# Two mixing layers of a hybrid decoder on one core: a new order of work on TensorE, ScalarE and VectorE

## The chip, the cores and the metric

The kernel runs on one core of one Trainium2 chip. Its time is the device time of one execution in microseconds (us); the median of several executions counts. Engines are named as in the profile: PE is TensorE (matmuls and transposes), DVE is VectorE, ACT is ScalarE, POOL is GpSimd, SP is the engine that issues the weight transfers (DMA).

## The reference, cut to what matters

Two layers on 256 tokens of width 1024. Each layer mixes tokens by three head groups that share one projection, then attends to a memory, then applies a feed-forward network (dense in layer 0, two of eight experts in layer 1).

```python
h = rms_norm(x, mix_norm_g[i])
u = h @ w_in[i]
u_conv, z, xbc, dt_raw, q, k, v, q_idx, k_idx, w_idx = parts
y_conv = conformer_conv(u_conv, ...)      # 31 taps, layer norm, silu, 256x256
y_ssd = ssd_mixer(z, xbc, dt_raw, ...)    # 4-tap conv of xbc, silu, chunks of 128
y_att = dsa_attention(q, k, v, q_idx, k_idx, w_idx, ...)
x = x + concat(y_conv, y_ssd, y_att) @ w_out[i]
x = x + memory_cross_attention(rms_norm(x, ..), rms_norm(mem, ..), ...)
x = x + (swiglu(...) if i % 2 == 0 else moe_swiglu(...))
```

`dsa_attention` scores the keys with eight index heads, keeps the 64 best keys of each query (top-k), and does a softmax attention over those. `ssd_mixer` needs `exp` of differences of a running sum of decays: with a mask it forms one 128x128 factor for each head and chunk.

## The kernel before

All arithmetic of the mixing is in float32. 256 tokens are two tiles (`tt` = 0, 1) of 128; the normed input is kept transposed in `HT`. The weights of a mixing layer come as 16 items of 1.5 MB into 8 slots of `W`. SP issues them strictly in the order of `ORDER`: place n goes into slot n % 8, and the load at place n + 8 first waits until PE has done its last read of the item at place n (`released`).

```python
                    if item >= WSLOTS:
                        done, k = released[item - WSLOTS]
                        sp.wait_ge(*done(L, k))
```

Items 0 to 3 hold the columns of the conv group and of `xbc` (`tile_pair(at)` computes tiles at and at + 1; tile t lies in item t // 3, so `tile_pair(6)` and half of `tile_pair(8)` read item 2), items 4 to 7 the columns of q, k, v, the index heads and dt (`u_item(item, tt)`), items 8 and 9 those of z (`z_half(tt)`), 10 and 11 the memory's keys and values (`mem_kv`), 12 to 15 the output projections.

Each engine runs a program written out by hand, in its order, with semaphores between them. PE writes its results in turn to four banks PA, which ACT empties, and to four banks PV, which DVE empties. `a_full`/`a_free` and `v_full`/`v_free` count the groups; the n-th group may be written when group n - 4 has been taken, and the taker must take the groups in PE's order. So a new order on PE is a new order on ACT and DVE, and the constants `A_...` name the group numbers that DVE waits for.

A mixing layer before the change runs, on PE: `tile_pair` 8 and 10 (the 31-tap convolution's input, which DVE then works on for some 24 us), u items 6, 7 and 4, index transposes, u item 5 and the index scores, `tile_pair` 0, 2, 4 and last 6, transposes of q and k, `z_half(0)`, attention logits, `z_half(1)`, transposes of `XC`, the decay sums (`TA`, bank by bank), attention values, the SSD products, the pointwise convolution, the memory's transposes and `mem_kv`, the transposes of y, and the output projection `w_out` (L469 into PV). DVE: 31 taps, index rotation, index scores (`add_scores`, L1574 to L1578), top-k (L1600 to L1618), the norm and rotation of q and k (L1623 to L1517), `TA` (L1634), the four-tap convolution of the xbc tiles (L1653, L1655), softmax, and the SSD products. ACT has the copies out of PA and all exponentials and silus; it loads a table when it changes between them.

`head_squares` is DVE's square and sum over heads. `softmax_in`, `softmax_exp` and `softmax_out` are the three steps of a softmax on DVE, ACT and DVE. `p_transposes` and `weighted_values` make the attention's output from the probabilities. `a_taken()` is a wait of PE until ACT has taken the last group. The memory input `H` is fetched by a transfer that ACT issues after the decay exponentials.

Of the kernel before, what the change touches and what calls it, by code (L numbers as in the profile page):

```python
# [34 lines left out]
P = 128  # L35
# [105 lines left out]
def trunk_kernel(nc, x_in, mem_in, pos_in, cols_in, rows_in, ffn_g_in, router_in, wmix, wffn, out):  # L141
    with ExitStack() as ctx:
# [272 lines left out]
        def pe_layer(pe, L):  # L415
# [190 lines left out]
            pe.wait_ge(*a_ready(L, 2))  # L606
            for tt in range(NT):
                for half in range(2):
                    bank = a_bank()
                    hs = slice(half * 4, half * 4 + 4)  # L610
                    pe.matmul(bank[:, :], ones[:, :], TA[:, tt, hs, :], start=True, stop=False)
                    pe.matmul(bank[:, :], ident_b[:, :], neg_ssd[:, :].unsqueeze(1).to_broadcast([P, 4, P]),
                              start=False, stop=True).then_inc(*a_full.up())
# [23 lines left out]

            pe.wait_ge(*xdd_ready(L, 1))
            pe.wait_ge(*a_free(L, b_group))
            bank = a_bank()  # L640
            for g in range(2):
                last = pe.matmul(bank[:, g * SEQ:(g + 1) * SEQ], btok[:, g, :], xdd[:, g * SEQ:(g + 1) * SEQ],
                                 start=True, stop=True)
            last.then_inc(*a_full.up())
            a_taken()
            bank = v_bank()
            for g in range(2):
                last = pe.matmul(bank[:, g * SEQ:(g + 1) * SEQ], XC[:, 6 + g, P:2 * P], st[:, g, :],
                                 start=True, stop=True)
            last.then_inc(*v_full.up())  # L650
# [9 lines left out]

            pe.wait_ge(*mem_ready(L, NT))
            transposes(list(range(KT)), lambda c, tt: H[:, tt, c * P:(c + 1) * P])
            a_taken()
# [7 lines left out]
            for tt in range(NT):  # L671
                mem_kv(tt)
            released[10] = released[11] = a_full, na[0]

# [385 lines left out]
        def act_layer(act, L):  # L1060
# [84 lines left out]
            def take_u(item):  # L1145

                width = WIDE if item < 7 else U_N - 3 * WIDE
                c0 = (item - 4) * WIDE
                return c0, width
# [14 lines left out]
            for item in (6, 7, 4):  # L1164
                c0, width = take_u(item)
                for tt in range(NT):
                    copy_group(U[:, tt, c0:c0 + width], group()[:, 0:width])
# [9 lines left out]
            c0, width = take_u(5)  # L1177
            copy_group(U[:, 0, c0:c0 + width], group()[:, 0:width])
# [5 lines left out]
            for n in range(4):  # L1184
                take_scores(n)
            copy_group(U[:, 1, c0:c0 + width], group()[:, 0:width])
            for n in range(4, 6):
                take_scores(n)
            copy_group(XR[:, 0:2, 3:3 + SEQ], pair_of(group()))
            for n in range(6, 8):  # L1190
                take_scores(n)
            act.wait_ge(*qk_ss(L, 1))
            rstd(2, 16, HD, qk_rstd)
            for at in range(2, KT, 2):
                copy_group(XR[:, at:at + 2, 3:3 + SEQ], pair_of(group()))
            for at in (0, 2):
                copy_group(qkT[:, at:at + 2, :], pair_of(group()))
# [5 lines left out]
            for tt in range(NT):  # L1203
                act.activation(Z[:, tt, :], group()[:, :], ACT.Silu).then_inc(*a_free.up())
# [855 lines left out]
```

## Time and profile before

| what | value |
|---|---|
| time, median of 3 runs | 1514.9 us (1514.9 to 1516.19) |
| the profiled execution's own time | 1508.93 us |
| its span, first to last instruction | 1506.8 us |
| PE busy | 1393.6 us, 92% of the span |
| DVE, ACT, POOL busy | 1025.6, 852.1, 30.8 us |
| chain that ended last | PE 83%, ACT 7%, DVE 5%, issue 2%, DMA 2% |

The profile is one execution. A busy time is summed over instructions; an idle time stands with what ended it. In the chain that ended last the profile goes back from the last instruction, at each step to what released it. The mixing of layer 0 up to the output projection lies at 13.5 to 173.9 us of the span, that of layer 1 at 444.3 to 611.7; the rest is memory attention and the feed-forward networks.

### The profile page before, as it was taken

The numbers are of one execution on the slowest core, as the hardware profiler recorded it, in microseconds if no ns is written. First come the engines' busy times: TensorE is split into PE (matmuls) and PEld (weight loads), VectorE is DVE, ScalarE is ACT, GpSimd is POOL, SyncE is SP. The second block draws the span as 40 slices with busy tenths as digits, with TensorE's granted clock in tenths as the row PEclk, the third lists the DMA queues.
The fourth block names the chain that finished last, engine by engine and source line by source line (L and its number), as shares of the span: only waits on it lengthen the run. The fifth ranks groups of instructions, "written<-read, shape, count | busy, mean of one in ns | idle before, by whom it ended". The sixth has DMA issues, their size and how long they took to land.

```text
span 1506.8 us, 22910 instructions
## 1 busy us (share of the span) xinstructions
PE 1393.6 (92%) x8814; PEld 1185.3 (79%) x8814; DVE 1025.6 (68%) x1539; ACT 852.1 (57%) x1295; POOL 30.8 (2%) x68
## 2 busy tenths in 40 slices
PE   7978978999989978977999999999999999999996
PEld 5666656999977756647888888888888888898885
DVE  3784234445437663145888888888888898888887
ACT  3214245344432224153777777777777877777775
POOL 1000000000000000000000000000000000000000
PEclk9999998999999987996999999999999999999998
DMA  9027322445640082313898998989989989899893
GB/s 368 0 105 300 126 84 88 165 172 186 233 167 1 1 344 103 149 36 123 317 380 337 375 389 309 367 354 368 386 315 371 402 296 376 348 373 387 309 368 141
DMA packets 37421, 377.41 MB, mean 250 GB/s; under 512 B 4560, under 2 KB 4832, under 8 KB 7680
## 3 DMA queue, kind: packets, MB, share of 16 engines
q1 hardware_dynamic: 33696, 365.97, 62.3%
q0 software_dynamic: 2416, 8.54, 2.3%
q10 hardware_dynamic: 1264, 2.29, 0.5%
q8 instruction: 31, 0.51, 0.1%
q14 instruction: 14, 0.11, 0.0%
HBM read 371.53 MB, written 5.24 MB: 250 GB/s over the span
## 4 chain that ended last, share of the span: by engine, by line
PE 83%; ACT 7%; DVE 5%; issue 2%; DMA 2%; ACTq 0%; POOLq 0%; DVEq 0%; POOL 0%
PE PA L469 13%; PE PA L776 13%; PE PA L778 13%; PE PA L777 13%; PE PA L803 6%; PE PA L799 6%; PE PA L800 6%; PE PV L469 4%; DVE cacc L1529 3%; ACT FB_R L1078 2%; PE PV L894 1%; DMA W<-wmix_dram 1%; ACT HT L1078 1%; PE PA L531 1%; PE PV L634 1%
## 5 line engine op out<-in xcount | busy, mean ns | idle before, releaser
L1483 DVE TENSOR_TENSOR W_R<-W,FB_R 128x2048 fp32r<-128x2048 f32 (+1 forms) x399 | 699.8, 1756 | 128.6 <-ACT FB_R L1078 128.0
L1078 ACT ACTIVATE FB_R<-W 128x2048 fp32r<-128x2048 f32 (+1 forms) x399 | 591.2, 1482 | 7.6 <-PE PV L803 7.4
L776 PE MATMUL PA<-FB_R,HT_R 128*96 128x256 f32 x1408 | 404.8, 288 | 2.9 <-DVE HT_R L1483 2.9
L778 PE MATMUL PA<-FB_R,HT_R 128*96 128x256 f32 x1408 | 394.8, 280 | 0.0
L777 PE MATMUL PA<-W_R,HT_R 128*96 128x256 f32 x1408 | 394.3, 280 | 0.0
L776 PEld LDWEIGHTS PA<-FB_R,HT_R 128*96 128x96 f32 x1408 | 228.2, 162 | 13.7 <-issue 3.0
L777 PEld LDWEIGHTS PA<-W_R,HT_R 128*96 128x96 f32 x1408 | 228.3, 162 | 10.6
L778 PEld LDWEIGHTS PA<-FB_R,HT_R 128*96 128x96 f32 x1408 | 227.8, 162 | 0.0
L469 PE MATMUL PA<-W,HT 128*128 128x384 f32 (+3 forms) x576 | 150.1, 420 | 27.6 <-issue 18.6
L799 PE MATMUL PA<-FB_R,U_R 128*96 128x512 f32 (+1 forms) x396 | 156.4, 395 | 8.1 <-ACT U_R L1078 8.1
L469 PEld LDWEIGHTS PA<-W,HT 128*128 128x128 f32 x576 | 100.2, 194 | 74.7 <-issue 23.7
L800 PE MATMUL PA<-W_R,U_R 128*96 128x512 f32 (+1 forms) x396 | 155.1, 392 | 0.0
L1316 ACT ACTIVATE U<-PA 96x128 f32<-96x128 f32 (+1 forms) x198 | 56.6, 286 | 136.5 <-PE PA L778 136.5
L803 PE MATMUL PA<-FB_R,U_R 128*96 128x512 f32 (+1 forms) x396 | 125.7, 399 | 7.2 <-DVE U_R L1483 6.7
L1078 ACT ACTIVATE U_R<-PV 128x96 fp32r<-128x96 f32 x176 | 43.9, 249 | 138.4 <-PE PV L894 138.4
L1772 DVE TENSOR_TENSOR U<-U,PA 96x128 f32<-96x128 f32 (+1 forms) x198 | 58.0, 293 | 76.7 <-ACT U L1316 76.7
L776 PE MATMUL PA<-H_R,FB_R 128*128 128x256 f32 x352 | 99.8, 284 | 2.5 <-DVE HT_R L1483 2.5
L778 PE MATMUL PA<-H_R,W_R 128*128 128x256 f32 x352 | 100.4, 285 | 0.0
L777 PE MATMUL PA<-HT_R,FB_R 128*128 128x256 f32 x352 | 100.4, 285 | 0.0
L803 PEld LDWEIGHTS PA<-FB_R,U_R 128*96 128x96 f32 (+1 forms) x396 | 63.0, 164 | 41.3 <-DVE U_R L1483 18.2
L469 PE MATMUL PA<-HT,W 128*128 128x256 f32 x384 | 88.3, 391 | 3.3 <-ACT HT L1078 2.4
L469 PEld LDWEIGHTS PA<-HT,W 128*128 128x128 f32 x384 | 74.7, 196 | 15.8 <-ACT HT L1078 2.7
(304 smaller groups left out, 1430.1 us busy)
## 6 DMA issues: line engine op xcount, KB each, us to landing
W<-wffn_dram SPq DMA_DIRECT2D x200, 1536.0 KB, 8.7
W<-wmix_dram SPq DMA_DIRECT2D x32, 1536.0 KB, 14.5
H<-mem_dram ACTq DMA_DIRECT2D x2, 1024.0 KB, 6.6
X<-x_dram SPq DMA_DIRECT2D x2, 512.0 KB, 4.4
normed_rows<-H POOLq DMA_DIRECT2D x1, 1024.0 KB, 10.9
out_dram<-X POOLq DMA_DIRECT2D x1, 1024.0 KB, 12.6
H<-normed_rows,next_tok POOLq DMA_INDIRECT x8, 11.2
out_dram<-Z,this_tok POOLq DMA_INDIRECT x8, 8.7
```

Source lines behind the costliest of these rows:

```text
L469: last = pe.matmul(dst, lhsT, rhs, start=(i == 0), stop=(i == len(pairs) - 1))
L776: pe.matmul(dst, a_high, b_high, start=start, stop=False, skip_group_check=True)
L777: pe.matmul(dst, a_high, b_low, start=False, stop=False, skip_group_check=True)
L778: return pe.matmul(dst, a_low, b_high, start=False, stop=stop, skip_group_check=True)
L799: pe.matmul(bank, high(i), wh[:, half[i]], start=(t == 0), stop=False, skip_group_check=True)
L800: pe.matmul(bank, high(i), wl[:, half[i]], start=False, stop=False, skip_group_check=True)
L803: last = pe.matmul(bank, low(i), wh[:, half[i]], start=False, stop=(t == FT - 1), skip_group_check=True)
L1078: return act.activation(dst, src, ACT.Copy, scale=scale)
L1316: act.activation(dst[:, t % 2, :], GU[t % 2][0:dst.shape[0], 0:n], ACT.Silu) \
L1483: return v.tensor_tensor(dst, whole, high, ALU.subtract)
L1529: ins = v.scalar_tensor_tensor(out=cacc[:, j, :], in0=x, scalar=w, in1=cacc[:, j, :], op0=ALU.mult, op1=ALU.add)
L1772: v.tensor_tensor(dst[:, i, :], src[:, i, :], GU[i][0:dst.shape[0], n:2 * n], ALU.mult) \
```

## The change

It reorders the mixing layers on all three engines and in the load order; the arithmetic is the same. Items 0 and 1 are loaded ahead of items 4 and 5. On PE the xbc tiles come early (`tile_pair` 6 and 0 ahead of the index transposes, 2 and 4 around the first index scores), and u items 4 and 5 come after the index scores, with the decay sums between them. `z_half(0)`, the `XC` transposes, the q and k transposes, the logits and `z_half(1)` follow. The probabilities' transposes and the attention values go behind the memory's transposes, around `mem_kv(0)` and `mem_kv(1)`. DVE does the four-tap convolutions between the index scores and `TA` ahead of top-k, and the squares of q and k after top-k. ACT does the decay exponentials ahead of the memory's squares, and those ahead of the silus. Two `head_squares` use another scratch tile (`rl` in place of `prob`), since the probabilities now live longer. The diff, cut to its core (`short_conv(i)` is the four-tap convolution's old loop body for tile pair (6, 0, 2, 4)[i], `take_u(item, tt)` the old copy into `U`):

```diff
-ORDER = (2, 3, 6, 7, 4, 5, 0, 1) + tuple(range(8, 16))
-
-
-A_SIG, A_U, A_INDEX, A_QK, A_XBC = 4, 8, (16, 17, 18, 19, 21, 22, 24, 25), 20, (23, 26, 27, 28)
-A_SEG, A_KV, A_MQ, A_LOGITS = 36, 50, (56, 58), (61, 63)
+ORDER = (2, 3, 6, 7, 0, 1, 4, 5) + tuple(range(8, 16))
+
+
+A_SIG, A_U, A_INDEX, A_QK, A_XBC = 4, 8, (15, 16, 17, 18, 21, 22, 23, 24), 32, (9, 10, 14, 19)
+A_SEG, A_KV, A_MQ, A_LOGITS = 30, 49, (56, 58), (61, 63)
...
-            for item in (6, 7, 4):
+            for item in (6, 7):
                 for tt in range(NT):
                     u_item(item, tt)
+            for at in (6, 0):
+                tile_pair(at)
             pe.wait_ge(const_ready, 3)
             pe.wait_ge(*conv_acc(L, 1))
             accumulate(v_bank()[:, 0:SEQ], [(ones[:, :], cacc[:, j, :]) for j in range(2)]).then_inc(*v_full.up())
@@ -558,20 +560,16 @@
             transposes([0, 1, 2, 3], lambda c, tt: U[:, tt, U_QI + c * P:U_QI + (c + 1) * P])
             transposes([0], lambda c, tt: kk[:, tt, :])
             index_group = na[0]
-            u_item(5, 0)
-            pe.wait_ge(*conv_centred(L, 1))
-            accumulate(a_bank()[:, 0:SEQ], [(ones[:, :], ctmp[:, j, :]) for j in range(2)]).then_inc(*a_full.up())
+            tile_pair(2)
             pe.wait_ge(*a_free(L, index_group))
             for pair in range(4):
                 index_scores(0, pair)
-            u_item(5, 1)
-            for pair in range(2):
+            tile_pair(4)
+            pe.wait_ge(*conv_centred(L, 1))
+            accumulate(a_bank()[:, 0:SEQ], [(ones[:, :], ctmp[:, j, :]) for j in range(2)]).then_inc(*a_full.up())
+            for pair in range(4):
                 index_scores(1, pair)
-            tile_pair(0)
-            for pair in range(2, 4):
-                index_scores(1, pair)
-            for at in (2, 4):
-                tile_pair(at)
+
             pe.wait_ge(*a_ready(L, 1))
...
-            tile_pair(6)
-
-            pe.wait_ge(*rope_ready(L, 2))
-            transposes([0, 1, 2, 3], lambda c, tt: U[:, tt, c * P:(c + 1) * P])
-            qk_group = na[0]
-            z_half(0)
-            pe.wait_ge(*a_free(L, qk_group))
-            for tt in range(NT):
-                att_logits(tt, qkT[:, 0:2, :], qkT[:, 2:4, :], P * (tt + 1))
-            z_half(1)
...
-            last.then_inc(*v_full.up())
+            for tt in range(NT):
+                u_item(4, tt)
             pe.wait_ge(*a_ready(L, 2))
...
+            for tt in range(NT):
+                u_item(5, tt)
+            z_half(0)
+
+            pe.wait_ge(*xc_ready(L, 4))
+            for tt in range(NT):
+                bank = v_bank()
+                for j in range(4):
+                    last = pe.transpose(bank[:, j * P:(j + 1) * P], XC[:, j, tt * P:(tt + 1) * P], ident[:, :])
+                last.then_inc(*v_full.up())
+            bank = v_bank()
+            for tt in range(NT):
+                for g in range(2):
+                    o = (tt * 2 + g) * P
+                    last = pe.matmul(bank[:, o:o + P], XC[:, 4 + g, tt * P:(tt + 1) * P],
+                                     XC[:, 6 + g, tt * P:(tt + 1) * P], start=True, stop=True)
+            last.then_inc(*v_full.up())
+
+            pe.wait_ge(*rope_ready(L, 2))
+            transposes([0, 1, 2, 3], lambda c, tt: U[:, tt, c * P:(c + 1) * P])
+            a_taken()
+            for tt in range(NT):
+                att_logits(tt, qkT[:, 0:2, :], qkT[:, 2:4, :], P * (tt + 1))
+            z_half(1)
...
-            pe.wait_ge(*p_ready(L, 1))
-            p_transposes(0, 1)
-            a_taken()
-            weighted_values(1, lambda s, h: U[:, s, U_V + h * HD:U_V + (h + 1) * HD])
-            pe.wait_ge(*p_ready(L, 2))
-            p_transposes(1, 2)
-            a_taken()
-            weighted_values(2, lambda s, h: U[:, s, U_V + h * HD:U_V + (h + 1) * HD])
...
+            st_group = na[0]
+
             pe.wait_ge(*mem_ready(L, NT))
             transposes(list(range(KT)), lambda c, tt: H[:, tt, c * P:(c + 1) * P])
-            a_taken()
+            mt_group = na[0]
+            pe.wait_ge(*a_free(L, st_group))
+            bank = v_bank()
+            for g in range(2):
+                last = pe.matmul(bank[:, g * SEQ:(g + 1) * SEQ], XC[:, 6 + g, P:2 * P], st[:, g, :],
+                                 start=True, stop=True)
+            last.then_inc(*v_full.up())
+
+            pe.wait_ge(*p_ready(L, 1))
+            p_transposes(0, 1)
...
+            pe.wait_ge(*a_free(L, mt_group))
+            mem_kv(0)
+            pe.wait_ge(*a_free(L, mt_group + 1))
+            weighted_values(1, lambda s, h: U[:, s, U_V + h * HD:U_V + (h + 1) * HD])
+            pe.wait_ge(*p_ready(L, 2))
+            pe.wait_ge(*a_free(L, na[0]))
+            p_transposes(1, 2)
+            pt_group = na[0]
+            mem_kv(1)
             released[10] = released[11] = a_full, na[0]
+            pe.wait_ge(*a_free(L, pt_group))
+            weighted_values(2, lambda s, h: U[:, s, U_V + h * HD:U_V + (h + 1) * HD])
...
+            for n in range(4, 8):
                 take_scores(n)
-            copy_group(U[:, 1, c0:c0 + width], group()[:, 0:width])
-            for n in range(4, 6):
-                take_scores(n)
-            copy_group(XR[:, 0:2, 3:3 + SEQ], pair_of(group()))
-            for n in range(6, 8):
-                take_scores(n)
-            act.wait_ge(*qk_ss(L, 1))
-            rstd(2, 16, HD, qk_rstd)
-            for at in range(2, KT, 2):
-                copy_group(XR[:, at:at + 2, 3:3 + SEQ], pair_of(group()))
-            for at in (0, 2):
-                copy_group(qkT[:, at:at + 2, :], pair_of(group()))
-            for at in range(0, KT, 2):
-                act.wait_ge(*xbc_conv(L, at // 2 + 1))
-                act.activation(XC[:, at:at + 2, :], XC[:, at:at + 2, :], ACT.Silu).then_inc(*xc_ready.up())
-            act.wait_ge(*conv_norm(L, 1))
-            act.activation(ctmp[:, :, :], cacc[:, :, :], ACT.Silu).then_inc(*conv_out.up())
-            for tt in range(NT):
-                act.activation(Z[:, tt, :], group()[:, :], ACT.Silu).then_inc(*a_free.up())
-            nc.scalar.preload_act_table_set(LOG_EXP)
-
-            for tt in range(NT):
-                softmax_exp(tt, P * (tt + 1), tt + 1)
+            for tt in range(NT):
+                take_u(4, tt)
...
+                take_u(5, tt)
+            act.wait_ge(*qk_ss(L, 1))
+            rstd(2, 16, HD, qk_rstd)
             act.wait_ge(in_mem, 16 * (L + 1))
             squares(H, 18)
             rstd(18, NT, D_MODEL, mem_rstd)
 
+            for i, at in enumerate((6, 0, 2, 4)):
+                act.activation(XC[:, at:at + 2, :], XC[:, at:at + 2, :], ACT.Silu).then_inc(*xc_ready.up())
+            act.wait_ge(*conv_norm(L, 1))
+            act.activation(ctmp[:, :, :], cacc[:, :, :], ACT.Silu).then_inc(*conv_out.up())
+            act.activation(Z[:, 0, :], group()[:, :], ACT.Silu).then_inc(*a_free.up())
+            for at in (0, 2):
+                copy_group(qkT[:, at:at + 2, :], pair_of(group()))
+            act.activation(Z[:, 1, :], group()[:, :], ACT.Silu).then_inc(*a_free.up())
+            copy_group(btok[:, :, :], group()[:, 0:2 * P].rearrange("p (g n) -> p g n", g=2))
+            nc.scalar.preload_act_table_set(LOG_EXP)
+            for tt in range(NT):
+                softmax_exp(tt, P * (tt + 1), tt + 1)
+            copy_group(XC[:, 0:2, :], pair_of(group()))
+            copy_group(st[:, :, :], pair_of(group()))
+            take_tiles(MT, KT, lambda k: col("mem_g", k))
+            take_p(1)
...
             take_kv(0)
+            take_o(qiT[:, 0:2, :], 0)
             act.wait_ge(*y_ss(L, 1))
             rstd(28, 4, D_SSD // 2, y_rstd)
+            take_p(2)
             take_kv(1)
+            take_o(qiT[:, 0:2, :], 1)
...
+            for i in (0, 1):
+                short_conv(i)
+            for n in range(4):
+                add_scores(n)
+            short_conv(2)
+            dve.wait_ge(*conv_rstd(L, 1))
...
+            for n in range(4, 8):
+                add_scores(n)
+            short_conv(3)
+            bank = group()
...
+            dve.wait_ge(*a_ready(L, 1))
+            for tt in range(NT):
+                ins = v.tensor_tensor(TA[:, tt, :, :], tri[:, :].unsqueeze(1).to_broadcast([P, SSD_H, P]),
+                                      along(dts[:, 4, tt, :], P), ALU.mult)
+            ins.then_inc(*a_ready.up())
+
+
+            for tt in range(NT):
+                d = slice(tt * P, (tt + 1) * P)
+                note(v.tensor_tensor(score[:, tt, d], score[:, tt, d], neg_att[:, :], ALU.add))
+            for i in range(TOPK // 8):
...
+            dve.wait_ge(*a_free(L, A_QK))
+            head_squares(U[:, :, 0:2 * D_ATT], HD, 2, qk_ss)
+            dve.wait_ge(*qk_rstd(L, 1))
...
+            rotate(rt_qk, 0, 2 * ATT_H).then_inc(*rope_ready.up())
...
+            for tt in range(NT):
+                softmax_in(tt, P * (tt + 1), abias[:, tt, :])
...
+            dve.wait_ge(*mem_rstd(L, 1))
+            for tt in range(NT):
+                v.tensor_scalar(H[:, tt, :], H[:, tt, :], rs[:, 18 + tt:19 + tt], None, ALU.mult) \
+                    .then_inc(*mem_ready.up())
             for tt in range(NT):
                 bank = group()
                 v.tensor_tensor(ysk[:, tt, :], ysk[:, tt, :], bank[:, :], ALU.add).then_inc(*v_free.up())
-            dve.wait_ge(*mem_rstd(L, 1))
-            for tt in range(NT):
-                v.tensor_scalar(H[:, tt, :], H[:, tt, :], rs[:, 18 + tt:19 + tt], None, ALU.mult) \
-                    .then_inc(*mem_ready.up())
+            for tt in range(NT):
+                softmax_out(tt, P * (tt + 1), tt + 1)
...
-            head_squares(ysk[:, :, :], D_SSD // 2, 28, y_ss)
+            head_squares(ysk[:, :, :], D_SSD // 2, 28, y_ss, tmp_at=rl.rearrange("p a b s -> p (a b) s"))
```

## Rows read from the trace of the kernel before

**Rows 1.** Timeline of PE, layer 0 (start us, us, engine line op out<-in xcount [idle before <-releaser]).
```profile
29.11 26.43 PE L469 MATMUL PA<-W,HT 128*128 128x384 f32 x96
...
65.79 5.40 PE L469 MATMUL PA<-W,HT 128*128 128x384 f32 x16
...
80.36 14.08 PE L469 MATMUL PA<-HT,W 128*128 128x256 f32 x64
...
102.08 1.04 PE L451 MATMUL PA<-ident,U 128*128 128x128 f32 x8
112.27 9.35 PE L469 MATMUL PA<-W,HT 128*128 128x384 f32 x32 [9.15 <-issue]
121.55 1.68 PE L522 MATMUL PV<-qkT 64*128 64x128 f32 x16
123.16 7.21 PE L469 MATMUL PA<-W,HT 128*128 128x384 f32 x32
```

**Rows 2.** What the weight queue waited for, span 0 to 260 us.
```profile
SPq L955 <- PE PA L469: 96.0, 1, 96.0
```

**Rows 3.** Who waited for the weight loads of L955, whole span (us, times).
```profile
  PE PA L469: 18.6, 2
```

**Rows 4.** Mixing of each layer: us, busy (x) of PE, PEld, DVE, ACT, POOL, clock, DMA, GB/s.
```profile
13.50:173.90 160.40, 142.50 (x668) 106.32 (x668) 94.14 (x235) 47.53 (x115) 0.00 (x0) 0.95 0.41 167
444.30:611.70 167.40, 149.19 (x668) 112.08 (x668) 93.77 (x233) 44.70 (x111) 0.00 (x0) 0.90 0.26 102
```

**Rows 5.** Timeline of DVE, layer 0.
```profile
65.68 0.29 DVE L1574 TENSOR_SCALAR score<-rl,U 128x128 f32<-128x128 f32 x1 [6.34 <-ACT rl L1157]
...
74.86 1.22 DVE L1456 TENSOR_TENSOR prob<-U 128x1024 f32<-128x1024 f32 x1
...
83.17 0.49 DVE L1600 TENSOR_TENSOR score<-score,neg_att 128x128 f32<-128x128 f32 x2
...
96.07 0.68 DVE L1623 TENSOR_TENSOR U<-U,rs 128x512 f32<-128x512 f32 x1
...
100.31 2.35 DVE L1634 TENSOR_TENSOR H<-tri,dts 128x1024 f32<-128x1024 f32 x2
102.58 0.18 DVE L1639 COPY cum<-PV 128x32 f32<-128x32 f32 x1
...
103.04 0.73 DVE L1653 TENSOR_SCALAR FB<-FB,cols 128x256 f32<-128x256 f32 x2
...
106.43 0.73 DVE L1653 TENSOR_SCALAR FB<-FB,cols 128x256 f32<-128x256 f32 x2
...
140.22 2.35 DVE L1689 TENSOR_TENSOR FB<-FB,PV 128x1024 f32<-128x1024 f32 x2 [2.22 <-ACT FB L1218]
```

**Rows 6.** Timeline of ACT, layer 0.
```profile
103.88 1.28 ACT L1200 ACT_TABLE_LOAD   x1
...
106.55 0.63 ACT L1200 ACTIVATE FB<-FB 128x512 f32<-128x512 f32 x1 [1.40 <-DVE FB L1655]
...
146.10 1.05 ACT L1101 ACTIVATE rl<-H 128x1024 f32<-128x1024 f32 x1
...
148.78 0.20 ACT L1097 ACTIVATE rs<-rs 128x2 f32<-128x2 f32 x1
```

**Rows 7.** Short stretches with the clock (columns as in rows 4; clock 1.00 is full).
```profile
107.00:112.00 5.00, 0.00 (x0) 0.00 (x0) 4.82 (x13) 0.81 (x2) 0.00 (x0) 0.50 1.01 430
112.00:116.00 4.00, 3.73 (x6) 2.18 (x7) 3.86 (x10) 0.63 (x1) 0.00 (x0) 0.50 1.02 436
116.00:120.00 4.00, 4.00 (x14) 2.37 (x13) 0.71 (x2) 1.15 (x2) 0.00 (x0) 0.92 1.01 430
...
567.00:571.00 4.00, 1.09 (x7) 0.62 (x6) 1.78 (x3) 4.00 (x17) 0.00 (x0) 0.95 0.79 268
571.00:577.00 6.00, 4.79 (x32) 3.92 (x32) 2.31 (x3) 2.04 (x4) 0.00 (x0) 0.50 0.18 69
577.00:584.00 7.00, 7.00 (x35) 6.82 (x33) 0.69 (x1) 3.07 (x7) 0.00 (x0) 0.50 0.00 0
```

More of the change, by code:

```diff
@@ L581, in pe_layer @@
             last.then_inc(*v_full.up())
[L582 to L586 removed]
+            for tt in range(NT):
+                u_item(4, tt)
+            pe.wait_ge(*a_ready(L, 2))
+            for tt in range(NT):
+                for half in range(2):
+                    bank = a_bank()
+                    hs = slice(half * 4, half * 4 + 4)
+                    pe.matmul(bank[:, :], ones[:, :], TA[:, tt, hs, :], start=True, stop=False)
+                    pe.matmul(bank[:, :], ident_b[:, :], neg_ssd[:, :].unsqueeze(1).to_broadcast([P, 4, P]),
+                              start=False, stop=True).then_inc(*a_full.up())
+            for tt in range(NT):
+                u_item(5, tt)
             z_half(0)
[L588 to L591 removed]
             pe.wait_ge(*xc_ready(L, 4))
@@ L636, in pe_layer @@
                 last.then_inc(*v_full.up())
[L638 to L644, printed above, removed]
-            a_taken()
[L646 to L649, printed above, removed]
-            last.then_inc(*v_full.up())
             pe.wait_ge(*conv_out(L, 1))
@@ L659, in pe_layer @@
             released[9] = a_full, na[0]
+            pe.wait_ge(*xdd_ready(L, 1))
+            pe.wait_ge(*a_free(L, b_group))
+            bank = a_bank()
+            for g in range(2):
+                last = pe.matmul(bank[:, g * SEQ:(g + 1) * SEQ], btok[:, g, :], xdd[:, g * SEQ:(g + 1) * SEQ],
+                                 start=True, stop=True)
+            last.then_inc(*a_full.up())
+            st_group = na[0]
             pe.wait_ge(*mem_ready(L, NT))
             transposes(list(range(KT)), lambda c, tt: H[:, tt, c * P:(c + 1) * P])
-            a_taken()
+            mt_group = na[0]
[3 more added lines that the diff above has]
+                last = pe.matmul(bank[:, g * SEQ:(g + 1) * SEQ], XC[:, 6 + g, P:2 * P], st[:, g, :],
+                                 start=True, stop=True)
+            last.then_inc(*v_full.up())
+            pe.wait_ge(*p_ready(L, 1))
+            p_transposes(0, 1)
             kv0, kv1 = k_tiles(arrived(10), WIDE), k_tiles(arrived(11), P)
@@ L1163, in act_layer @@
             nc.scalar.preload_act_table_set(LOG_EXP)
-            for item in (6, 7, 4):
-                c0, width = take_u(item)
-                for tt in range(NT):
-                    copy_group(U[:, tt, c0:c0 + width], group()[:, 0:width])
+            for item in (6, 7):
+                take_u(item, 0)
+                take_u(item, 1)
+            for at in (6, 0):
+                copy_group(XR[:, at:at + 2, 3:3 + SEQ], pair_of(group()))
             act.wait_ge(*dt_in(L, 1))
@@ L1580, in add_scores, with short_conv @@
                         dve.wait_ge(*score_used(L, n + 1))
+            def short_conv(i):
+                at = (6, 0, 2, 4)[i]
+                dve.wait_ge(*a_free(L, A_XBC[i]))
+                for tap in range(SSD_CONV):
+                    for tile in (at, at + 1):
+                        w = col("ssd_w", tile * SSD_CONV + tap)
+                        x = XR[:, tile, tap:tap + SEQ]
+                        if tap == 0:
+                            ins = v.tensor_scalar(XC[:, tile, :], x, w, col("ssd_b", tile), ALU.mult, ALU.add)
+                        else:
+                            ins = v.scalar_tensor_tensor(out=XC[:, tile, :], in0=x, scalar=w, in1=XC[:, tile, :],
+                                                         op0=ALU.mult, op1=ALU.add)
+                        if tap == SSD_CONV - 1 and tile % 2:
+                            ins.then_inc(*xbc_conv.up())
+                        else:
+                            note(ins)
+                    if tap < SSD_CONV - 1:
+                        dve.wait_ge(*dve_step(L, dve_step.count(L)))
+            for i in (0, 1):
+                short_conv(i)
             for n in range(4):
                 add_scores(n)
+            short_conv(2)
             dve.wait_ge(*conv_rstd(L, 1))
@@ L1694, in dve_layer @@
             for tt in range(NT):
-                bank = group()
-                v.tensor_tensor(ysk[:, tt, :], ysk[:, tt, :], bank[:, :], ALU.add).then_inc(*v_free.up())
+                softmax_in(tt, P * (tt + 1), abias[:, tt, :])
+            dve.wait_ge(*ecum_ready(L, 1))
+            dve.wait_ge(*v_free(L, nv[0]))
+            v.tensor_tensor(xdd[:, :].rearrange("p (h d) -> p h d", h=SSD_H),
+                            xd[:, 0, :].rearrange("p (h d) -> p h d", h=SSD_H), along(ecum[:, 0, :], SSD_P),
+                            ALU.mult).then_inc(*xdd_ready.up())
             dve.wait_ge(*mem_rstd(L, 1))
@@ L1700, in dve_layer @@
                     .then_inc(*mem_ready.up())
+            for tt in range(NT):
+                bank = group()
+                v.tensor_tensor(ysk[:, tt, :], ysk[:, tt, :], bank[:, :], ALU.add).then_inc(*v_free.up())
+            for tt in range(NT):
+                softmax_out(tt, P * (tt + 1), tt + 1)
             bank = group()
```

76 lines of the change are left out of this document (13 added, 63 removed).

## Prediction

> **What bounds the kernel now.** I read four views. First the page: PE is busy 92% of the span and 83% of the chain that ended last, so time is won only where PE idles or runs at its lower clock. Then the stretches of the two mixings [rows 4]: in layer 0 PE is busy 142.5 of 160.4 us, so it idles 17.9 us; in layer 1 149.2 of 167.4, so 18.2 us idle, and the same 668 matmuls take 6.7 us more, at a mean clock of 0.90 against 0.95. Both are the change's to win: at most 36 us of idle time and the clock's share. Then PE's timeline of layer 0 [rows 1]: half of the idle time is one hole, 9.15 us before `z_half(0)` at 112.3 us, which no engine released ("issue"). Last, why: the weight queue waited 96.0 us for one PE group [rows 2], and PE waited 18.6 us in two waits for loads of L955 [rows 3], one in each layer. The item at place 8 (z) goes into the slot of item 2, and PE read item 2 last in `tile_pair(6)`, which ends at about 102.1, where the q and k transposes start [rows 1]. The load could start only there and took ten us, with all later items standing behind it in SP's queue though their slots were long free. Every other hole is a hand-over of 0.7 to 2.1 us in which PE waits for an ACT copy; together 17.9 - 9.15 = 8.8 us.
>
> The hole costs a second time. The clock is at 0.50 (1.2 GHz) from 107 on, after PE had stood still, and it stays there until between 116 and 120 [rows 7], so `z_half(0)` takes 9.35 us where `z_half(1)`, the same work at full clock, takes 7.21 [rows 1]: 2.1 us. In layer 1 the clock falls once more, at about 571, after 4 us with 1.09 busy, and is still at 0.50 from 577 to 584 although PE is busy 7.00 of 7.00 us [rows 7]. That is where the 6.7 us of layer 1 go.
>
> **The change, part by part.** PE's matmuls are the same in number and shape, so at equal clock its busy time does not change; I walk the new order through layer 0 on the old clock of the span and look for its idle time.
>
> *Load order and early xbc tiles.* Item 2 is read last by `tile_pair(6)`, which now starts when u items 6 and 7 are done. The six u groups end at 55.5 [rows 1]; two of them are now later (5.2 us each, a little under the 5.40 of a row of 16 such matmuls [rows 1]), so `tile_pair(6)` starts at 45.2 and, at 14.08 / 2 = 7.0 us a pair [rows 1], ends at 52.2. The z load starts there. `z_half(0)` comes at about 105 (below), so 50 us cover a load of ten; if that cover were gone the cost would be the old 9.15. Later slots come free at about 68, 77, 91 and 105, and the output projection is at 160, so no other item is near its use. Gain 9.15 us, and 2.1 of clock. Items 4 and 5, loaded last now, are needed only from 80 on.
>
> *DVE up to top-k.* The first index score stood at 65.7 [rows 5]. Ahead of it PE now has three tile pairs (21.1) in place of three u groups (15.6), and loses 1 us of a column sum (moved behind) and the wait for the rotation: 69.4. The time ahead of it, 59 to 69, where DVE idled 6.34 us [rows 5], takes two four-tap convolutions of 3.4 each (106.43 - 103.04 [rows 5]). DVE scores until 72.4, does the third convolution until 75.8, and waits for the variance, which PE makes after `tile_pair(4)`: 69.4 + 8 + about 1 for ACT = 78.5. From there: normalising 1.5, four scores 4.2, the fourth convolution 3.4, decay sums 0.5, `TA` 2.3 (102.58 - 100.31 [rows 5]): 90.4. Top-k with its mask is 96.07 - 83.17 = 12.9 us [rows 5]: 103.3. So top-k ends seven us later than before.
>
> *PE meanwhile.* Scores and sums to 80.3, u item 4 to 90.7, decay matmuls 4.3 to 95.0 (`TA` at 90.4 is just in time), u item 5 to 105.4, `z_half(0)` 7.0 to 112.4. No hole.
>
> *The new chain to the silus.* Squares of q and k wait for u item 5's copy, 105.9, and take 2 x 1.22 [rows 5]: 108.4. ACT stands in its program at exactly this wait and can do nothing behind it: `rstd` 0.6, the memory's squares and `rstd` 148.98 - 146.10 = 2.9, the table 1.28, four silus of 0.6 [rows 6]: 115.6. PE has been ready for the `XC` transposes since 112.4. **New hole: 3.2 us.** Bounds: 0, if DVE and ACT come 3 us earlier than I place them, and 6 if 3 later; I take 3.2, since every link is a row. The 2.9 of memory squares in it were beside PE work before.
>
> *Behind it.* `XC` transposes and products 1.8, q and k transposes 0.9, hand-over to ACT 0.8. The fourth logits bank needs the bank of the `XC` products, which DVE gives back after four operations of 0.6 and the `LM` product of 2.35 [rows 5]: at 121.1, a wait of 0.9. Then `z_half(1)` to 128.6, which covers the softmax inputs, `xdd` and the scaling of the memory. ACT waits for `z_half(1)` with btok and all exponentials behind it; these end at 134.6, while PE has the SSD diagonal (to 132.6), the pointwise convolution and the state product (to 135.2) and the memory's transposes. MT's copies hold `mem_kv(0)` back for 0.8, the copy of the first attention values the next transposes for 0.6, and the y transposes end in 1.3 as before. The hand-overs that go are 8.8 less the last 1.3.
>
> *Sum of idle time.* New: 3.2 + 0.8 + 0.9 + 0.8 + 0.6 + 1.3 = 7.6 us. Layer 0 wins 17.9 - 7.6 = 10.3 us, layer 1 18.2 - 7.6 = 10.6.
>
> *Clock.* What goes: 2.1 in each layer at `z_half(0)`, some 0.9 at the attention values of layer 0 (their share at half clock), and in layer 1 that and 6.7 more: 3.0 and 9.7. What may come: the 3.2 us hole is followed within 6 us by waits of 0.8 and 0.9, with small products between. The 4 us before the fall in layer 1 were such a patchwork [rows 7]. I expect the clock to fall there once, at a cost between 0 and the 9.7 of layer 1, and take 2.3 in each layer, near the 2.1 of the nearest row, since wide matmuls of `z_half(1)` follow, as there. The Trainium skill ("TensorE: Matmul & The Clock Gate", What's actually happening) says that the throttled state is the default and that activity releases it; `z_half(0)` agrees, but the stretch 577 to 584, fully busy at 0.50, does not [rows 7]. By the rule alone no fall could outlast `z_half(1)` and the sum below would stand; by the row it can, and that is a rival.
>
> *Sum.* Layer 0: 10.3 + 3.0 - 2.3 = 11.0. Layer 1: 10.6 + 9.7 - 2.3 = 18.0. Together 29 us. The profiled execution's own time is 1508.9 (2.1 more than its span), so 1479.9 like for like; the median of the runs is 6 above it, so 1514.9 - 29 = **1486 us**. Memory attention and the feed-forward networks keep their code, slots and distances and cost nothing; slot 1 is even free 17 us earlier.
>
> **Rivals.**
> *The clock stays low behind the new hole.* If it does not come back in `z_half(1)`, the diagonal's narrow matmuls run at half speed as in layer 1 before, 6.7 us a layer: 1493 for one layer, 1499 for both. For it: [rows 7]; against: it came back within 8 us in layer 0 with the wide matmuls of `z_half(0)`.
> *No fall, or a smaller hole.* Without the 2.3 in each layer, and with the hole halved: 29 + 4.6 + 3.2 = 37, so 1478. For it: DVE's chain is made of short links which I rounded up; against: the hole comes straight from ACT's order.
> *The wait only moves.* If the ten us were the transfer queue's own slowness and not the slot, the z load would still come late, and only the small hand-overs would go: 1515 - 5. Against it: the load stood behind one PE group for 96.0 us [rows 2].
> *Slower: DVE arrives late.* Everything from the silus on hangs on the wait for the squares of q and k behind top-k. Each us by which DVE is later than 108.4 there is a us of PE time, twice. It decides from 29 / 2, so about 15 us a layer later, 123: then PE gets no faster, and more makes it slower; 20 us would give 1515 + 11 = 1526. The Trainium skill ("TensorE: Matmul & The Clock Gate", Architectural detail) calls ACT and DVE strict first-in first-out queues, which is what makes this wait bind. Against it: DVE has idle stretches of 2.7 us before each of its two waits in my walk, and no operation of it grows.
>
> **How the numbers follow.** Forecast as above 0.52; clock stays low in one or both layers 0.18; no fall or smaller hole 0.20; wait only moves 0.03; late DVE 0.04; small mixtures around no change 0.03. The range goes from the second rival's 1478 less 3 of rounding to the first's 1499 plus 4 for a wider hole: 1475 to 1503, which leaves out some 15%. A measurement of this kernel tells about 0.2%, 3 us, from no change. Faster: 0.52 + 0.18 + 0.20 + most of the moved wait = 0.93; the same 0.03; slower 0.04.
>
> **What the profile of the changed kernel would show.** Right: no "issue" wait of PE at `z_half(0)` in either layer and the weight queue's longest wait for a mixing load under 50 us; PE's wait at the `XC` transposes of about 3 us put down to ACT's silus; index scores starting near 69 and top-k near 90; the output projection starting near 161 in layer 0 (before 173.9), and 18 us nearer to its layer's start in layer 1. Wrong: a hole over 6 us before the `XC` transposes, a clock of 0.50 beyond `z_half(1)`, a wait of PE for `TA` at the decay matmuls, or a wait for a weight item at the output projection. The prediction would be wrong most likely by the clock, whose falls hang on how short waits happen to lie.

## The result and the profile after

The changed kernel took 1472.41 us (median of 4 runs, 1470.4 to 1474.04) against 1514.9 of the kernel before, measured beside it (4 runs, 1503.03 to 1516.19): a ratio of 0.9736, 95% interval 0.9685 to 0.9787. Faster was forecast, 1486 in a range of 1475 to 1503; the time lies 2.6 us below that range. Measured again later (experiment 9) it took 1473.6 (6 runs) against 1508.91 (11 runs), ratio 0.9758, interval 0.9727 to 0.9789. Over all measurements the kernel before ran 45 times with a median of 1508.9 and the changed one 10 times with 1473.5: about 35 us. Some 7 of the 42.5 us of the first comparison are therefore the luck of its four runs of before. The profiled executions compare at 1508.93 and 1471.14 us, 37.8 us.

The same two stretches as in [rows 4], mixing of layers 0 and 1, in the changed kernel (columns as there):

```profile
13.50:157.50 144.00, 137.75 (x669) 105.53 (x669) 94.17 (x235) 47.83 (x115) 0.00 (x0) 0.99 0.48 189
428.20:573.80 145.60, 139.40 (x668) 106.67 (x668) 93.78 (x233) 44.94 (x111) 0.00 (x0) 0.98 0.32 121
```

The mixings are 16.4 and 21.8 us shorter, and the rest of the span is 0.7 us longer. PE idles 6.2 us in each (before 17.9 and 18.2), and its busy time fell by 4.8 and 9.8 us with the same matmuls: that is the clock that PE was granted, 0.99 and 0.98 in place of 0.95 and 0.90. The chain that ended last, by engine, from the page:

```profile
PE 88%; ACT 7%; DVE 2%; issue 2%; DMA 1%; ACTq 0%; POOLq 0%; DVEq 0%; POOL 0%
```

PE's timeline of layer 0 after the change, to set beside [rows 1]:

```profile
93.17 17.43 PE L469 MATMUL PA<-W,HT 128*128 128x384 f32 x64
113.63 1.40 PE L599 MATMUL PV<-ident,FB 128*128 128x128 f32 x8 [3.03 <-ACT FB L1218]
114.82 1.91 PE L605 MATMUL PV<-FB 128*128 128x128 f32 x8
116.53 1.60 PE L451 MATMUL PA<-ident,U 128*128 128x128 f32 x8
118.82 1.68 PE L522 MATMUL PV<-qkT 64*128 64x128 f32 x16 [0.69 <-ACT qkT L1083]
120.43 7.21 PE L469 MATMUL PA<-W,HT 128*128 128x384 f32 x32
127.48 0.38 PE L618 MATMUL PA<-ident,FB 128*128 128x128 f32 x2
127.70 3.68 PE L626 MATMUL PV<-FB 128*128 128x64 f32 x32
...
137.83 7.18 PE L469 MATMUL PA<-W,HT 128*128 128x384 f32 x32 [0.75 <-ACT HT L1083]
...
157.46 4.14 PE L469 MATMUL PV<-W,FB 128*128 128x384 f32 x12 [1.22 <-ACT FB L1083]
```

The 9.15 us hole is gone: `z_half(0)` runs in the first row straight behind u item 5. In its place stands a wait of 3.03 us at the `XC` transposes. The three rows behind it are slow (1.40, 1.91, 1.60 us for what takes 1.04 to 1.09 at full clock), then the clock is back. Below, this is called a short fall of the clock; a long fall is one that lasts through the SSD diagonal, as from 571 us on in [rows 7]. The SSD diagonal (L626) takes 3.68 us, in layer 1 as well, and the output projection starts at 157.5 (before 173.9). The weight queue waits in five pieces, the longest 44.5 us, in place of one of 96.0 [rows 2]:

```profile
SPq L960 <- PE PA L469: 94.6, 5, 44.5
```

DVE and ACT on the way to the new wait, layer 0:

```profile
88.17 0.49 DVE L1637 TENSOR_TENSOR score<-score,neg_att 128x128 f32<-128x128 f32 x2
...
104.22 1.23 DVE L1458 TENSOR_TENSOR prob<-U 128x1024 f32<-128x1024 f32 x1 [3.06 <-ACT U L1083]
```

```profile
106.73 0.31 ACT L1101 ACTIVATE rs<-ss,eps 128x16 f32<-128x16 f32 x1 [2.55 <-DVE ss L1459]
107.07 0.22 ACT L1102 ACTIVATE rs<-rs 128x16 f32<-128x16 f32 x1
107.19 1.04 ACT L1106 ACTIVATE rl<-H 128x1024 f32<-128x1024 f32 x1
...
110.09 1.28 ACT L1218 ACT_TABLE_LOAD   x1
111.39 2.19 ACT L1218 ACTIVATE FB<-FB 128x512 f32<-128x512 f32 x4
```

Link by link this is the chain of the prediction: u item 5's copy, squares, `rstd`, memory squares, table, silus. What the prediction had wrong lies in the clock and in the median that it subtracted from.

### The profile page after: what moved, and what is told of

The parts are those of the page before. It is cut to its first block, busy times and chain, and to the rows that moved or that the text cites. A ratio compares the mean times of both kernels' runs of the same rounds, so it can differ in the third digit from the quotient of the medians.

```text
span 1469.3 us, 22914 instructions
## 1 busy us (share of the span) xinstructions
PE 1379.6 (94%) x8814; PEld 1179.1 (80%) x8814; DVE 1025.6 (70%) x1539; ACT 851.9 (58%) x1295; POOL 30.8 (2%) x68
## 4 chain that ended last, share of the span: by engine, by line
PE 88%; ACT 7%; DVE 2%; issue 2%; DMA 1%; ACTq 0%; POOLq 0%; DVEq 0%; POOL 0%
PE PA L469 16%; PE PA L781 14%; PE PA L783 14%; PE PA L782 14%; PE PA L808 6%; PE PA L804 6%; PE PA L805 6%; PE PV L469 4%; ACT FB_R L1083 2%; ACT HT L1083 1%; PE PV L899 1%; PE PV L805 1%; PE PV L808 1%; PE PV L804 1%; PE PA L531 1%
## 5 line engine op out<-in xcount | busy, mean ns | idle before, releaser
L469 PE MATMUL PA<-W,HT 128*128 128x384 f32 (+3 forms) x576 | 146.1, 412 | 6.6 <-ACT HT L1083 5.2
```

The costliest lines, as they stand in the source:

```text
L469: last = pe.matmul(dst, lhsT, rhs, start=(i == 0), stop=(i == len(pairs) - 1))
```

## The experiments

Ten more measurements follow, nine of them of an edited kernel and one (9) of the changed kernel again. Times are medians; "before" is the kernel before and "changed" the changed one (1473.5 over its 10 runs).

**1. The hole by itself.** The kernel before; ACT's copies and DVE's group numbers follow the order.

```diff
-            tile_pair(0)
+            tile_pair(6)
...
-            for at in (2, 4):
+            for at in (0, 2):
                 tile_pair(at)
...
-            tile_pair(6)
+            tile_pair(4)
```

> The kernel before with one edit: the xbc tile pairs run in the order 6, 0, 2, 4 in place of 0, 2, 4, 6, so PE's last read of item 2 ends near 79 us in place of 102 and the z load can start there. Theory (the hole before z_half(0) is the late release of one slot): no wait of PE put down to issue there, z_half(0) at full clock, 9.2 + 2.1 us less in each layer, about 22 us less in all, near 1492. Rival (the load itself is slow or the queue is busy): the wait moves and stays near ten us, time within 5 us of before. The waits around the attention values are untouched, so the low clock behind them and the spread of the times between executions should stay.

Measured 1488.57 us (6 runs, 1485.59 to 1492.59), before 1505.56 (23 runs): ratio 0.9876 (0.9834 to 0.9918), 17 us by the medians; its profiled run, 1486.3, is 22.6 us under that of before. Its PE rows of layer 0:

```profile
103.04 7.11 PE L469 MATMUL PA<-W,HT 128*128 128x384 f32 x32
...
133.86 7.09 PE L634 MATMUL PV<-FB 128*128 128x64 f32 x32
```

`z_half(0)` starts without a wait at full clock: the hole was one slot's late release. But here the SSD diagonal of layer 0 runs at half speed, 7.09 us. In the profile of before it did so in layer 1, and not in layer 0:

```profile
145.72 3.79 PE L634 MATMUL PV<-FB 128*128 128x64 f32 x32
...
577.18 7.09 PE L634 MATMUL PV<-FB 128*128 128x64 f32 x32
```

The edit leaves the long fall untouched. The two profiles show it in different layers.

**2. The clock by itself: work added to the kernel before.**

```diff
+            filler(2)
             p_transposes(0, 1)
+            filler(5)
             a_taken()
```

`filler(n)` writes n products of 128x256 into the next free PA bank, which nobody reads.

> The kernel before with work added and none taken away: PE does 2 and 5 matmuls of 128x256 whose results nobody reads, in the wait before the first probabilities' transposes and in the 2.1 us wait for their copy, in each layer; the outputs are the same. Theory (in the kernel before the clock falls behind these waits, for 3 us or for 20 us, and each long fall costs about 6.7 us; the executions near 1515 have two, the profiled one of 1509 had one, the one of 1503 none): the clock does not fall there, the time is near 1503 or below in every execution and the spread shrinks, although 14 matmuls were added. Rival (the clock has nothing to do with the spread): the time rises by 0 to 2 us and the spread stays 1503 to 1516.

Measured 1501.61 us (12 runs, 1496.23 to 1504.02) against 1505.56: ratio 0.9956 (0.9930 to 0.9981). Faster with 14 matmuls more. Its rows: the filler (a float32 product counts twice), and the diagonal of layer 0 and of layer 1:

```profile
141.27 2.32 PE L547 MATMUL PA<-HT,ones 128*128 128x256 f32 x10
...
147.01 3.79 PE L642 MATMUL PV<-FB 128*128 128x64 f32 x32
...
577.20 3.79 PE L642 MATMUL PV<-FB 128*128 128x64 f32 x32
```

The times of before, all 45, lie in three groups: 20 from 1502.4 to 1506.3, 8 from 1508.2 to 1509.6, 17 from 1513.2 to 1516.2, with mean clocks of 0.97, 0.965 and 0.96. The profiled one, 1508.93, has one long fall, worth 6.7 us of PE time [rows 4]. With the filler both upper groups are gone: no run is above 1504.02. That the groups are 0, 1 and 2 long falls fits this, the mean clocks and the steps of about 6. It is inferred: of the three groups only the middle one was profiled.

**3. The attention values moved back** to their place ahead of the SSD diagonal, in the changed kernel.

```diff
             b_group = na[0]
+            pe.wait_ge(*p_ready(L, 1))
+            p_transposes(0, 1)
+            a_taken()
+            weighted_values(1, ...)
+            pe.wait_ge(*p_ready(L, 2))
+            p_transposes(1, 2)
+            a_taken()
+            weighted_values(2, ...)
```

> The changed kernel with one part undone: the transposes of the probabilities and the attention values run right behind btok again, ahead of the SSD diagonal, and not around the memory's key and value products. Theory (the move hides the softmax and the copies): PE waits about 4.7 us for the first probabilities and 2 us for the second and for copies, 6 to 7 us idle a layer more, and the clock falls there at a cost between 1 and 7 us a layer: 14 to 28 us slower than the changed kernel, 1486 to 1500. Rival (the move is worth only the 0.7 to 2.1 us hand-overs of before): 3 to 8 us slower.

Measured 1501.83 us (12 runs, 1492.59 to 1502.84), 28 us above the changed kernel. Rows of its PE:

```profile
134.12 1.12 PE L531 MATMUL PA<-ident,prob 128*128 128x128 f32 x4 [4.64 <-DVE prob L1478]
...
141.59 7.09 PE L635 MATMUL PV<-FB 128*128 128x64 f32 x32
148.47 3.73 PE L469 MATMUL PA<-ctmp,W 128*128 128x256 f32 x8
```

```profile
571.98 7.09 PE L635 MATMUL PV<-FB 128*128 128x64 f32 x32
```

The wait is 4.64 us, as expected, and the diagonal is at half speed in both layers. The two mixings, up to the output projection (columns as in [rows 4]):

```profile
13.46:174.00 160.54, 148.29 (x669) 113.56 (x669) 94.22 (x235) 48.08 (x115) 0.00 (x0) 0.91 0.43 167
443.92:604.23 160.31, 148.07 (x669) 113.59 (x669) 93.96 (x233) 45.14 (x111) 0.00 (x0) 0.92 0.28 107
```

Against the changed kernel PE idles 6.0 us more in each and is busy 10.5 and 8.7 us longer, at the lower clock (1.7 of the 10.5 is chance at the start, see below).

**4. The same, with the wait filled**: `filler(10)` ahead of `p_transposes(0, 1)` and `filler(1)` behind it.

> The kernel with the attention values moved back (1501.8 us, its SSD diagonal at half clock in both layers) and work added: 10 unread matmuls of 128x256 in the 4.6 us wait for the first probabilities, and one each in the two hand-overs behind it. Theory (most of the 29 us that the values' move is worth is the long fall of the clock, not the waits): the clock holds, the diagonal takes 3.7 in place of 7.1 us in both layers, and the time falls by 2 x 9 = 18 us to about 1484; what stays above the changed kernel's 1472.4, some 12 us, is the waits. Rival (the waits are the whole price): no change, 1502.

Measured 1487.43 us (4 runs, 1487.21 to 1487.84): 14.4 us less than experiment 3, and the spread is gone. PE, layer 0:

```profile
129.24 4.48 PE L549 MATMUL PA<-tri,ones 128*128 128x256 f32 x20
...
139.45 3.79 PE L651 MATMUL PV<-FB 128*128 128x64 f32 x32
```

The diagonal is back at full clock. Filling the waits gave back 14.4 of the 28 us, 7.2 a fall, where 18 were expected; 14 are left where 12 were expected. The traces of experiment 3 put the split at some 17.5 us of clock and 12 of idle time. The filler delays PE a little itself, so 14.4 is the lower of the two readings of the clock's share.

**5. Both cheap edits on the kernel before** (1 and 2 together).

> The kernel before with the tile pairs in the order 6, 0, 2, 4 and, besides, the unread matmuls in the waits around the first probabilities (2 and 5 in each layer): the two cheap edits together, with none of the reordering of DVE and ACT. Alone they gave 1488.6 and 1501.6 us. Theory (the hole and the long fall are separate, and the rest of the change's gain is hand-overs): no hole and no long fall, about 1505.6 less 17 to 23 less the long falls that the first kernel still had: 1479 to 1483 with a spread under 5 us, so that 7 to 10 us to the changed kernel's 1472.4 are left for the reordering of the hand-overs. Rival (they overlap): 1487 to 1489, as the first alone.

Measured 1478.05 us (4 runs, 1475.84 to 1481.18), before 1508.72 (7 runs): ratio 0.9797 (0.9755 to 0.9839). The two are separate, and together they give some 31 of the 35 us. The changed kernel is 4.5 us faster still, less than the 7 to 10 expected; that is what all the rest of its new order is worth beyond these two edits.

**6. The new wait: memory squares behind the silus**, in the changed kernel.

```diff
-            act.wait_ge(in_mem, 16 * (L + 1))
-            squares(H, 18)
-            rstd(18, NT, D_MODEL, mem_rstd)
...
                 copy_group(qkT[:, at:at + 2, :], pair_of(group()))
+            act.wait_ge(in_mem, 16 * (L + 1))
+            squares(H, 18)
...
             nc.scalar.preload_act_table_set(LOG_EXP)
+            rstd(18, NT, D_MODEL, mem_rstd)
```

> The changed kernel with one edit: ACT does the squares of the memory input behind the copies of q and k and its rstd behind the next table load, not between the rstd of q and k and the silus. Theory (the new 3.0 us wait of PE at the XC transposes is ACT's program order, 2.9 us of memory squares ahead of the silus): the wait falls from 3.0 to under 0.5 us in each layer and the short fall of the clock behind it (about 1.8 us of longer transposes in layer 0) goes too: 3 to 5 us a layer, 6 to 10 us in all, near 1464. Rival (DVE's rotation of q and k is as late as the silus, or ACT's later wait for the squares delays the exponentials): the wait only moves to the q and k transposes or the memory transposes, gain under 2 us.

Measured 1467.83 us (6 runs, 1465.25 to 1469.94), 5.7 us under the changed kernel, a little under what was expected. PE, layer 0:

```profile
113.00 1.09 PE L599 MATMUL PV<-ident,FB 128*128 128x128 f32 x8 [0.24 <-ACT FB L1215]
...
118.70 1.13 PE L522 MATMUL PV<-qkT 64*128 64x256 f32 x4 [0.54 <-DVE m L1687]
...
119.76 7.21 PE L469 MATMUL PA<-W,HT 128*128 128x384 f32 x32
...
137.39 7.18 PE L469 MATMUL PA<-W,HT 128*128 128x384 f32 x32 [0.99 <-ACT HT L1083]
```

The wait fell from 3.03 to 0.24, and 0.24 more came at `mem_kv(0)`: 2.55 us a layer. The short fall is gone too, but that won nothing: PE now waits 0.54 us for the fourth logits bank, and `z_half(1)` starts 6.76 us after the `XC` transposes (119.76 - 113.00), as in the changed kernel (120.43 - 113.63 = 6.80).

**7. The new wait filled**: 7 unread products ahead of the wait for the silus, in the changed kernel.

> The changed kernel with 7 unread matmuls of 128x256 added in the 3.0 us wait of PE before the XC transposes, in each layer. Theory (the wait costs its 3.0 us and, by a short fall of the clock, up to 1.8 us more): the time falls by the fall's share only, 2 to 4 us to about 1469. Rival (the fall costs nothing): 1472 or a little above it.

Measured 1473.29 us (4 runs, 1471.12 to 1475.35): no gain, the rival was right. PE, layer 0:

```profile
95.94 17.43 PE L469 MATMUL PA<-W,HT 128*128 128x384 f32 x64
113.20 3.19 PE L549 MATMUL PV<-tri,ones 128*128 128x256 f32 x14
116.39 1.09 PE L614 MATMUL PV<-ident,FB 128*128 128x128 f32 x8
...
122.07 1.13 PE L522 MATMUL PV<-qkT 64*128 64x256 f32 x4 [0.51 <-DVE m L1702]
123.13 7.21 PE L469 MATMUL PA<-W,HT 128*128 128x384 f32 x32
```

The filler delays nothing: the transposes start 20.45 us after the row of u items 4 and 5, in the changed kernel 20.46. They run at full clock, and PE then waits 0.51 us for the logits bank. `z_half(1)` starts 6.74 us after the transposes, where the changed kernel with its slow rows needs 6.80. DVE's work on the results of the `XC` products sets when the fourth logits bank comes free, so the short fall lay wholly beside it and cost nothing.

**8. DVE made later**, to measure the slope of the chain: five products of 128x1024 behind top-k in the changed kernel.

```diff
+            for _ in range(5):
+                step(v.tensor_tensor(prob[:, 0, :, :]..., X[:, 0, :], X[:, 0, :], ALU.mult))
             dve.wait_ge(*a_free(L, A_QK))
```

> The changed kernel with DVE work added: five products of 128x1024 (1.26 us each, 6.3 us) behind top-k, ahead of the squares of q and k, in each layer; nobody reads the results. Theory (the wait at the XC transposes hangs on the chain from these squares through ACT, and DVE had 3.06 us idle there): 3.06 us are absorbed, PE's wait of 3.0 grows by 3.2 to 6.2 us in each layer, and the time by 6.5 us, plus up to 2 us a layer of clock: 1479 to 1483. Rival (the chain is not DVE's but ACT's alone): 1472, no change.

Measured 1481.35 us (6 runs, 1480.55 to 1484.33), 7.8 us above the changed kernel. What PE waited for, layer 0:

```profile
PE PV L599 <- ACT FB L1218: 6.2, 1, 6.2
```

```profile
119.52 1.97 PE L599 MATMUL PV<-ident,FB 128*128 128x128 f32 x8 [6.17 <-ACT FB L1218]
...
127.20 7.21 PE L469 MATMUL PA<-W,HT 128*128 128x384 f32 x32
```

6.3 us of DVE work came, 3.06 were absorbed, the wait grew by 3.1 to 6.17: beyond the cover one us of DVE is one us of PE. The chain starts with DVE's squares, and ACT's part follows (experiment 6). The two waits make 6.3 of the 7.8 us. Here the fall costs something: `z_half(1)` starts 7.68 us after the transposes in place of 6.80.

**9. The changed kernel again.**

> The changed kernel itself again, unedited, beside the kernel before. Theory (the kernel before has three groups of times, near 1503, 1509 and 1515, by the number of long falls of the clock, and the changed kernel has none): its runs lie within 1469 to 1475, the runs of before in the same three groups, and the ratio is near 0.978 and not 0.9736, since the median of before was 1514.9 by the luck of four executions. Rival (the first ratio stands): 0.972 to 0.975.

Measured 1473.60 us (1471.34 to 1475.27), ratio 0.9758 (0.9727 to 0.9789): between theory and rival, within the first interval. The runs of before fell into the three groups again (4, 3 and 4).

**10. The lesson applied outside the mixing**: experiment 6 with unread products in three more waits.

```diff
             mem_logits(1)
+            v_filler(10)
...
+            normed_transposes(2, 0)
+            v_filler(6)
+            normed_transposes(2, 1)
...
             if L % 2 == 0:
+                filler(5, PV[3])
```

> The changed kernel with the memory squares behind the silus (1467.8 us) and unread matmuls of 128x256 in three waits outside the mixing, in each layer: 10 in the 4.5 us wait for the memory attention's probabilities, 6 between the last two normed transposes, and in the dense layer 5 before its first product. In the changed kernel the clock is low behind these waits: the two groups of transposes take 1.97 us each, the projection 4.49 against 3.70, and the first dense products 0.41 against 0.28. Theory (the same lesson holds there): about 3.4 us a layer at the memory attention and 2 at the dense start, 7 to 9 us less, 1459 to 1461. Rival (the clock falls all the same, since only part of the waits is filled, or the added work delays PE): 1467 or above.

Measured **1458.91 us** (4 runs, 1457.22 to 1459.33), ratio to before 0.9661 (0.9621 to 0.9702), 14.6 us under the changed kernel and 8.9 under experiment 6. The stretch from 196 to 240 us, first in the changed kernel, then here (columns as in [rows 4]):

```profile
196.00:240.00 44.00, 32.07 (x179) 24.50 (x178) 21.31 (x33) 24.86 (x54) 1.48 (x3) 0.81 0.22 76
```

```profile
196.00:240.00 44.00, 40.52 (x254) 31.95 (x253) 25.45 (x37) 27.81 (x57) 1.48 (x3) 1.00 0.21 76
```

The clock is 1.00 in place of 0.81. The second stretch holds 75 matmuls more; 42 are unread (21 products, each counted twice), the rest is work that comes sooner. The two groups of probabilities' transposes, 1.97 us each in the changed kernel, take 1.09.

## Why the prediction was wrong

**Right, by its steps.** The hole was the late release of item 2's slot (experiment 1). The new wait at the `XC` transposes was put at 3.2 us and is 3.03, with the chain as described; top-k was put at 90.4 and starts at 88.2; the 2.2 us change nothing, since the squares behind it wait for u item 5's copy. The hand-overs of 0.8, 0.8, 0.6 and 1.3 are 0.69, 0.75, 0.53 and 1.22. Idle time: 7.6 us a layer forecast, 6.2 found. The 0.9 us for the logits bank did not appear, because slow transposes gave DVE time; with them fast it is 0.51 (experiment 7). For the rest of the 2.8 us of idle time in both layers the walk was rounded up. The rival of a late DVE has the right slope (experiment 8), but not its 15 us. Two readings of before were slightly off and do not move the sum: `z_half(0)` of layer 1 took 8.85 us, so its clock share was 1.6 us and not 2.1, and one of the hand-overs (0.68 us) waits for DVE and not for ACT.

**Wrong: the step "Clock" and the base of the sum.** The forecast is 13.5 us too high (1485.9 before rounding). 8.8 us of it show between the profiled executions (29 forecast, 37.8 found): 2.8 are the idle time, 6.4 are PE's busy time, which was to fall by 0.7 and 7.4 us and fell by 4.8 and 9.8, and -0.4 lies elsewhere. Of the 6.4: the new falls stretch three rows by 1.8 us a layer where 2.3 was taken, 1.1 in both; 1.7 is chance at the start, where the changed kernel's first two tile pairs took 14.08 us in place of 15.77 (seven of the ten later traces have 15.7 to 15.8, the changed kernel's own second one among them, and three 16.8 to 17.1); about 1.3 are rows of before at half clock that were counted too low; 2.3 are not placed. And charging the new fall at all was wrong in kind: at 3.0 us of wait it lies beside DVE's work, and filled it gave nothing back (experiment 7).

The other 4.7 us is the base. The prediction subtracted what one profiled execution shows, with one long fall, from a median of 1514.9 that lies in the group of the slowest, and took the 6 us between as an offset common to both kernels. It is not. By the groups of times and experiment 2 it is one more long fall in the kernel before, though no run of the slowest group was profiled; and the changed kernel has none, by its ten runs within 5 us and its diagonal of 3.68 us in both layers. The spread of the runs given (1514.9 to 1516.19) did not show the other groups; that the profiled execution was 6 us faster than all of them was the sign, and 6 is nearly the 6.7 of the fall in its own layer 1. With the second fall in the sum, 6.7 us more, it would have stood at about 1479, inside the range and still above the measured time. That the given runs all came from the slowest group was luck; reading the difference as an offset was not.

**The rival "the clock stays low behind the new hole"** did not come, at 3.0 us of wait or at 6.2. The clock was back ahead of `z_half(1)`, which takes 7.21 us in the changed kernel and in experiment 8 alike. The long falls in the traces all run through the attention values (outputs on 64 columns) and the diagonal (L634, L635: 128x64). Those shapes alone do not make one: layer 0 of before has the same rows behind the same waits, and its diagonal took 3.79 us. What decides it no run here shows. The prediction gave the values' move only the hand-overs it removes. Undoing it costs 28 us (experiment 3), about half of that by the clock: the move takes the waits away from in front of the diagonal, and no long fall was seen without them (experiments 2, 4 and 5).

## What to carry to other kernels

Before subtracting a gain from a median, ask which of the kernel's own times the profile shows: a difference of the size of a known clock fall may be a second fall, and a change that takes its cause away wins it too. A wait of PE is worth its length plus what the clock does behind it, and that depends on its place: in front of the attention values and the diagonal it about doubled, in front of the `XC` transposes 3 us of wait cost nothing more, because DVE set the pace behind them; where a wait can't be removed, unread products in it can pay (experiments 2, 4 and 10). In an ordered weight queue look for the one slot that is read last, since all later loads stand behind it.

## What was not expected of the hardware

PE can be busy throughout and not get its clock back: 7.00 of 7.00 us busy at 0.50 [rows 7] with 128x64 products. In experiment 3 the clock is 0.50 for 19 us, with PE busy 17.5 of them (columns as there):

```profile
134.00:153.00 19.00, 17.50 (x79) 15.15 (x80) 2.85 (x5) 4.25 (x12) 0.00 (x0) 0.50 0.03 14
```

The Trainium skill ("TensorE: Matmul & The Clock Gate", What's actually happening) says that activity releases the throttle; that agrees with `z_half(0)` before, where the clock returned within the row, and not with these stretches. Such a fall costs 6.7 us [rows 4] to 7.2 us (experiments 3 and 4). In the same kernel it comes in one layer and not in the other, and one kernel has groups of times 6 us apart, which fits its coming or not from execution to execution.
